# A transformer layer on eight cores: a second plain FFN pair, 23 bias copies instead of 128, and an FFN end without GpSimd arithmetic

### Which function is being tuned?

```python
def half_ffn(x, pre_g, post_g, w_gate, w_up, w_down):   # D = 1024, DFF = 2816
    h = rmsnorm(x, pre_g)
    return x + 0.5 * rmsnorm((silu(h @ w_gate) * (h @ w_up)) @ w_down, post_g)

def layer_prompt(x, p, rel_bias):
    x = half_ffn(x, ...ffn1...)
    h = rmsnorm(x, p['mix_pre_g'])
    qa, ka, va, logf, qb, kb, vb, ga, gb = in_projection(h, p['w_in'], p['b_f'])
    o_a = fox_prompt(qa, ka, va, logf)                    # causal, 8 heads, decay
    for g, (window, dil) in enumerate(DIL_PAIRS):         # 3 groups of 4 heads
        ... dilated_prompt(..., group_bias(rel_bias, g, window, dil), window, dil)
    o_b = combine_groups(parts, x.dtype)
    x = merge_branches(x, o_a, o_b, ga, gb, ...)
    return half_ffn(x, ...ffn2...), ...
```

### What was edited?

It makes five edits. Pair 1 is plain like pair 0 (`PLAIN = 2`), and norms and block differences stand later, within pair 1. The bias products stand at the start of TensorE's queue, in seven places of six banks, with their constants loaded first; ScalarE reads them after the first squares. The vectors are copied 23 times in DRAM, and row p is read from copy p // 8 + p % 8. The copies of the sample caches go out in six pieces. At the FFN's end VectorE does all eight row tiles and the sums of squares (`mix_tree`), ScalarE scales all eight tiles, GpSimd none; the second half's last products go ahead of the reading of their banks.

```diff
+PLAIN = 2
+COPIES = 16 + 8 - 1
...
-    s = [("start",)]
+    ahead = lambda step: [("ahead", step)]
+    bias = [("bias", n) for n in range(len(BIAS_PIECES) + 1)]
+    s = [("start",)] + sum((ahead(step) for step in bias), [])
...
-    s += [("pre_square", 0), ("pre_square", 1)]
+    s += [("pre_square", 0), ("pre_square", 1)] + bias
...
-    s += [("gate1", 0, 0), ("up1", 0, 0), ("pre_sum", 0), ("pre_sum", 1), ("gate_scale", 0, 0), ("up_scale", 0, 0)]
-    s += [("bias", n) for n in range(len(BIAS_PIECES) + 1)]
-    s += [("gate1", 1, 0), ("norm", 0), ("up1", 1, 0), ("norm", 1), ("gate_scale", 1, 0), ("up_scale", 1, 0)]
-    s += [("pre_sum", 2), ("pre_sum", 3), ("gate1", 0, 1), ("norm", 2), ("up1", 0, 1), ("norm", 3)]
-    s += [("gate_scale", 0, 1), ("up_scale", 0, 1), ("t_sum", 1), ("gate1", 1, 1), ("t_sum", 3), ("t_sum", 2), ("t_split", 1)]
-    s += [("up1", 1, 1), ("b_split", 1), ("gate_scale", 1, 1), ("up_scale", 1, 1)]
+    scale = lambda f, half: [("gate_scale", f, half), ("up_scale", f, half)]
+    s += [("gate1", 0, 0), ("up1", 0, 0), ("pre_sum", 0), ("pre_sum", 1)] + scale(0, 0) + [("gate1", 1, 0), ("up1", 1, 0)]
+    s += scale(1, 0) + [("pre_sum", 2), ("pre_sum", 3), ("gate1", 0, 1), ("norm", 0), ("up1", 0, 1), ("norm", 1)] + scale(0, 1)
+    s += [("gate1", 1, 1), ("norm", 2), ("up1", 1, 1), ("norm", 3)] + scale(1, 1)
...
-    first = both(0)
-    s += first[:2] + [("t_sum", 4), ("t_split", 2), ("t_split", 3)] + first[2:] + [("t_split", 4), ("b_split", 2), ("b_split", 3)]
-
+    s += both(0)
+    s += [("gate1", 2, 0), ("up1", 2, 0)] + scale(2, 0) + [("gate1", 3, 0), ("up1", 3, 0)] + scale(3, 0)
+    s += [("gate1", 2, 1), ("t_sum", 1), ("up1", 2, 1)] + scale(2, 1) + [("t_sum", 3), ("t_sum", 2), ("t_split", 1)]
+    s += [("gate1", 3, 1), ("b_split", 1), ("up1", 3, 1)] + scale(3, 1)
+    first = both(1)
+    s += first[:2] + [("t_sum", 4)] + first[2:4] + [("t_split", 2)] + first[4:7] + [("t_split", 3)] + first[7:11] + [("t_split", 4)]
+    s += first[11:]
+    s += [("b_split", 2), ("b_split", 3)]
-    for i in range(1, FFN_ITERS):
-        s += win("gate", i) + (both(i - 1) if 1 < i < last else []) + win("up", i)
+    for i in range(PLAIN, FFN_ITERS):
+        s += win("gate", i) + (both(i - 1) if PLAIN < i < last else []) + win("up", i)
...
-    s += one[:2] + [("post_sum", 0)] + one[2:4] + [("post_sum", 1), ("post_row", 0)] + two[:1] + [("post_row", 1)] + two[1:2]
-    s += [("mix_high", 0)] + two[2:4] + [("mix_high", 1)] + one[4:] + two[4:5] + [("mix_square", 0)] + two[5:6]
-    s += [("mix_square", 1)] + two[6:]
-    s += ahead(ka(0)[0]) + [("post_sum", 2), ("post_sum", 3)] + ahead(ka(1)[0]) + [("post_row", 2), ("post_row", 3)]
-    s += [("mix_sum", 0), ("mix_sum", 1)] + ahead(ka(2)[0]) + [("mix_row", 0), ("mix_row", 1)] + ahead(ka(3)[0])
...
+    s += one[:2] + pair("post_sum", 0) + one[2:4] + pair("post_row", 0) + all_ahead(two[:4])
+    s += one[4:6] + [("mix_high", 0)] + one[6:] + [("mix_high", 1)] + all_ahead(two[4:])
+    s += two[:4] + [("mix_square", 0)] + two[4:6] + ahead(ka(0)[0]) + two[6:] + [("mix_square", 1)] + pair("mix_tree", 0)
+    s += ahead(ka(1)[0]) + pair("post_sum", 2) + pair("mix_sum", 0) + pair("post_row", 2) + ahead(ka(2)[0]) + pair("mix_row", 0)
...
-            bank = 6 + step[1] % 2
+            bank = (3, 4, 5, 6, 7, 2, 5)[step[1]]
...
-            dve.wait_ge(post_sq, KD * (q // 2 + 1))
-            for k in range(DVE_TILES):
-                last = dve.scalar_tensor_tensor(out=acc[:, k, quarter(q)], in0=acc[:, k, quarter(q)], scalar=gains[:, 1, k:k + 1],
-                                                in1=rinv[:, q % 2, :], op0=ALU.mult, op1=ALU.mult)
-            last.then_inc(post_normed, 1)
+            dve.wait_ge(post_scaled, KD * (q // 2 + 1))
+            part = acc[:, :, quarter(q)]
+            dve.tensor_tensor(part, part, rinv[:, q % 2:q % 2 + 1, :].broadcast_to([P, KD, QUART]), ALU.mult
+                              ).then_inc(post_normed, 1)
...
-        def pool_mix_squares(pool, q):
-
-            pool.wait_ge(squares, 4 + q + 1)
+        def dve_mix_tree(dve, q):
+
+            dve.wait_ge(squares, 4 + q + 1)
...
-                src = bass.AP(bias_rows[g], hd * P * wide + at, [[wide - 1, P], [1, w]])
+                src = bass.AP(bias_rows[g], hd * COPIES * wide + at, [[wide - 8, P // 8], [wide - 1, 8], [1, w]])
...
                     if step[1] == 1:
-                        for n, (g, c0, c1) in enumerate(BIAS_PIECES):
-                            pool.dma_start(sel_c[n], ...)
...
+                    act.wait_ge(mm_done, PRODUCTS["bias", len(BIAS_PIECES)].n + 1)
...
-                    if m >= DVE_TILES:
-                        act.activation(acc[:, m, cs], acc[:, m, cs], ACT.Copy, scale=gains[:, 1, m:m + 1]
-                                       ).then_inc(post_scaled, 1)
+                    act.activation(acc[:, m, cs], acc[:, m, cs], ACT.Copy, scale=gains[:, 1, m:m + 1]).then_inc(post_scaled, 1)
```

More of the change, by code:

```diff
@@ L55 @@
 MORE_RAW, MORE_SPLIT = 5, 4
-AHEAD = 5
+LOOK_AHEAD = 5
 SCALE = HD ** -0.5
@@ L160, in schedule @@
     ka = lambda p: [("key", "a", p, 0, part) for part in range(2)]
     va = lambda n: [("value", "a", n, t) for t in range(KD)]
+    all_ahead = lambda steps: sum((ahead(step) for step in steps), [])
+    pair = lambda name, q: [(name, q), (name, q + 1)]
     one, two = down(last - 1, 0), down(last, 0)
@@ L164, in schedule @@
     one, two = down(last - 1, 1), down(last, 1)
-    s += one[:2] + [("post_sum", 0)] + one[2:4] + [("post_sum", 1), ("post_row", 0)] + two[:1] + [("post_row", 1)] + two[1:2]
-    s += [("mix_high", 0)] + two[2:4] + [("mix_high", 1)] + one[4:] + two[4:5] + [("mix_square", 0)] + two[5:6]
-    s += [("mix_square", 1)] + two[6:]
-    s += ahead(ka(0)[0]) + [("post_sum", 2), ("post_sum", 3)] + ahead(ka(1)[0]) + [("post_row", 2), ("post_row", 3)]
-    s += [("mix_sum", 0), ("mix_sum", 1)] + ahead(ka(2)[0]) + [("mix_row", 0), ("mix_row", 1)] + ahead(ka(3)[0])
-    s += [ka(0)[0], ("mix_high", 2)] + ahead(va(0)[0]) + [ka(1)[0], ("mix_high", 3)] + ahead(va(0)[1]) + [ka(2)[0], ka(3)[0]]
-    s += va(0)[:3] + [("mix_square", 2)] + va(0)[3:4] + [("mix_square", 3), ("forget", 0)] + va(1)[:4]
-    s += [("mix_sum", 2), ("mix_sum", 3), ("mix_row", 2), ("mix_row", 3), ("forget", 1)]
+    s += one[:2] + pair("post_sum", 0) + one[2:4] + pair("post_row", 0) + all_ahead(two[:4])
+    s += one[4:6] + [("mix_high", 0)] + one[6:] + [("mix_high", 1)] + all_ahead(two[4:])
+    s += two[:4] + [("mix_square", 0)] + two[4:6] + ahead(ka(0)[0]) + two[6:] + [("mix_square", 1)] + pair("mix_tree", 0)
+    s += ahead(ka(1)[0]) + pair("post_sum", 2) + pair("mix_sum", 0) + pair("post_row", 2) + ahead(ka(2)[0]) + pair("mix_row", 0)
+    s += ahead(ka(3)[0]) + [ka(0)[0], ka(1)[0], ("mix_high", 2)] + ahead(va(0)[0]) + [("mix_high", 3)] + ahead(va(0)[1])
+    s += [ka(2)[0], ka(3)[0]] + va(0)[:3] + [("mix_square", 2), ("mix_tree", 2)] + va(0)[3:4] + [("mix_square", 3), ("mix_tree", 3)]
+    s += [("forget", 0)] + va(1)[:4] + pair("mix_sum", 2) + pair("mix_row", 2) + [("forget", 1)]
     kb = lambda pair: [("key", "b", pair, g, part) for g in range(3) for part in range(len(K_PARTS[g]))]
@@ L253 @@
 SCHEDULE = schedule()
+AHEAD = {step[1] for step in SCHEDULE if step[0] == "ahead"}
 VALUE_COL = {("a", n): COL_VA + 256 * n for n in range(2)}
@@ L349, in plan @@
         if step[0] in ("gate1", "up1"):
-            bank = 4 * step[2] + 2 * step[1] + (step[0] == "up1")
+            bank = 4 * step[2] + 2 * (step[1] % 2) + (step[0] == "up1")
         elif step[0] == "bias":
-            bank = 6 + step[1] % 2
+            bank = (3, 4, 5, 6, 7, 2, 5)[step[1]]
         elif step[0] == "pre_sum":
@@ L372, in plan @@
             turn += 1
-        follows = step[0] == "win" and step[3] > 3 or step[0] == "down1" and step[1] == FFN_ITERS - 1
+        follows = step == ("bias", len(BIAS_PIECES)) or step[0] == "win" and step[3] > 3 or step[0] == "down1" and step[1] == FFN_ITERS - 1
         before = None if follows else user.get(bank)
@@ L481, in splits_at @@
             first_use.setdefault(n, i)
-    key = lambda step: ("ahead", step) if ("ahead", step) in SCHEDULE else step
+    key = lambda step: ("ahead", step) if step in AHEAD else step
     at, place = {("pre_high", 0): [0], ("pre_square", 0): [1], ("pre_square", 2): [2]}, 0
@@ L494, in splits_at @@
         else:
-            place = max(place, first_use[n - AHEAD], first_use[WIDE_FROM])
+            place = max(place, first_use[n - LOOK_AHEAD], first_use[WIDE_FROM])
         at.setdefault(key(steps[place]), []).append(u.n)
@@ L678, in build @@
         bias_vec = [nc.dram_tensor(f"bias_vec{g}", [HPG, SPAN[g] + P], F32) for g in range(3)]
-        bias_rows = [nc.dram_tensor(f"bias_rows{g}", [HPG, P, SPAN[g] + P], F32) for g in range(3)]
+        bias_rows = [nc.dram_tensor(f"bias_rows{g}", [HPG, COPIES, SPAN[g] + P], F32) for g in range(3)]
         x_keep = nc.dram_tensor("x_keep", [P, KD, NO], F32).ap()
```

(104 more changed lines are left out.)

8 lines of the change are left out of this document (removed).

### Where does the old version spend its time?

How to read it: one execution, slowest core, us unless ns; L and a number is a source line. 1 busy time by engine, 2 the same in 40 slices (tenths; PEclk the granted TensorE clock), 3 DMA queues, 4 the chain that set the end, 5 groups by cost and what they waited for, 6 DMA issues and landing times. The chain is left out here.

```text
span 1457.4 us, 17488 instructions; the slowest of 8 cores (1437.4 to 1457.4 us)
## 1 busy us (share of the span) xinstructions
PE 1262.3 (87%) x6550; PEld 1062.1 (73%) x6550; DVE 814.8 (56%) x1274; ACT 543.9 (37%) x1000; POOL 325.0 (22%) x316
## 2 busy tenths in 40 slices
PE   3577899899989899989989668889999798888997
PEld 2355677677767687768777558768898686778997
DVE  6584445445545455456546884455543485467874
ACT  3434331313222131213224434444333343466773
POOL 3601231222313131312321243100001243040100
PEclk9688899999999999999999889889999687588999
DMA  6210120202021221202035112221222672564882
GB/s 190 58 58 15 58 80 30 87 29 73 30 87 30 86 75 47 72 32 87 29 129 178 41 58 59 83 80 49 78 66 82 210 215 57 178 213 158 286 270 80
DMA packets 46046, 139.34 MB, mean 96 GB/s; under 512 B 10385, under 2 KB 14170, under 8 KB 44900
## 3 DMA queue, kind: packets, MB, share of 16 engines
q1 hardware_dynamic: 31568, 111.17, 23.2%
q0 software_dynamic: 8976, 15.75, 3.7%
q10 hardware_dynamic: 5420, 11.31, 2.6%
HBM read 135.79 MB, written 9.78 MB: 100 GB/s over the span
## 5 line engine op out<-in xcount | busy, mean ns | idle before, releaser
L746 DVE TENSOR_TENSOR w_lo<-w_raw,w_hi 128x1024 fp32r<-128x1024 f32 (+2 forms) x247 | 259.8, 1067 | 149.0 <-ACT w_hi L738 146.6
L738 ACT ACTIVATE w_hi<-w_raw 128x1024 fp32r<-128x1024 f32 (+2 forms) x247 | 213.5, 883 | 149.6 <-PE ps L821 87.3
L819 PE MATMUL ps<-h,w_hi 128*128 128x512 f32 (+3 forms) x480 | 196.9, 410 | 68.5 <-DVE w_lo L746 48.6
L821 PE MATMUL ps<-h,w_lo 128*128 128x512 f32 (+3 forms) x480 | 192.7, 402 | 0.0
L820 PE MATMUL ps<-h,w_hi 128*128 128x512 f32 (+3 forms) x480 | 192.7, 401 | 0.0
L819 PEld LDWEIGHTS ps<-h,w_hi 128*128 128x128 f32 x480 | 95.9, 200 | 95.9 <-DVE w_lo L746 55.4
L746 DVE TENSOR_TENSOR w_lo<-factor_sums,w_hi 128x512 fp32r<-128x512 f32 x80 | 55.3, 691 | 181.8 <-ACT w_hi L738 181.5
L851 PE MATMUL ps<-block,w_hi 128*128 128x512 f32 x320 | 127.2, 398 | 11.7 <-DVE product_sums L973 11.6
L853 PE MATMUL ps<-block,w_lo 128*128 128x512 f32 x320 | 126.6, 396 | 0.0
L852 PE MATMUL ps<-block,w_hi 128*128 128x512 f32 x320 | 126.1, 394 | 0.0
L738 ACT ACTIVATE w_hi<-factor_sums 128x512 fp32r<-128x512 f32 x80 | 49.3, 626 | 197.2 <-PE ps L821 97.8
(11 more groups left out here) (367 smaller groups left out, 2691.0 us busy)
## 6 DMA issues: line engine op xcount, KB each, us to landing
w_raw<-w_chunks SPq DMA_DIRECT2D x203, 512.0 KB, 4.8
x_again<-x_t ACTq DMA_DIRECT2D x4, 1024.0 KB, 8.6
x_quarter<-x_t ACTq DMA_DIRECT2D x3, 1024.0 KB, 15.9
bias_rows<-bias_vec POOLq DMA_DIRECT2D x3, 1024.0 KB, 23.3
w_raw<-w_chunks SPq DMA_DIRECT2D x8, 384.0 KB, 4.7
bias<-bias_rows POOLq DMA_DIRECT2D x8, 256.0 KB, 4.9
cache_rows<-cache_b ACTq DMA_DIRECT2D x4, 384.0 KB, 4.4
bias<-bias_rows POOLq DMA_DIRECT2D x8, 160.0 KB, 4.2
```

Source lines behind the costliest of these rows:

```text
L738: last = act.activation(dst(hi_of), src, ACT.Copy)
L746: last = dve.tensor_tensor(dst(lo_of), src, dst(hi_of).bitcast(F32), ALU.subtract)
L819: pe.matmul(out, hi, r_hi, start=(first and n == 0), stop=False, skip_group_check=not (first and end))
L821: last = pe.matmul(out, lo, r_hi, start=False, stop=(end and n == tiles - 1), skip_group_check=not (first and end))
```

### How long did it take before?

| | us |
|---|---|
| median of 3 runs | 1459.81 (1452.28 to 1497.41) |
| profiled execution, its own time | 1459.42 |
| span of its slowest core (8 cores: 1437.4 to 1457.4) | 1457.4 |
| TensorE busy | 1262.3 (87%) |
| VectorE busy | 814.8 (56%) |
| ScalarE busy | 543.9 (37%) |
| GpSimd busy | 325.0 (22%) |

### What was expected?

Where the change acts, the order of work was taken to bind, not TensorE's speed. 1459.8 us less 28 (start), 8 (FFN's end) and 1 (fewer bias copies) gave about 1423 us, 8 in 10 between 1405 and 1446.

### Did it help?

New time over old: 0.9615, so faster.

The changed kernel takes 1400.6 us (median of 4 runs, 1400.58 to 1406.43) beside 1460.0 us: a ratio of 0.9615, 95% interval 0.9574 to 0.9655. The profiled execution took 1400.58 us; its slowest core's span is 1398.8 us (8 cores: 1384.3 to 1398.8). Where a kernel's list of runs holds disturbed ones, its ratio leaves them out.

What follows compares the result with a forecast made beforehand.

Steps and rivals of the forecast that it cites:

- the three terms of its sum: Savings taken from 1459.8 us: 28 us at the start, 8 at the FFN's end, 1 from fewer bias copies.
- The FFN's end: The keys' chunk split before the second half's banks are read: 8 us of the 13.1 us TensorE waits there.
- the start: Before 180 us: 28 us less, from bias products run early and a second plain pair, net of added matmuls and waits.
- Fewer copies: Bias vectors copied in 23 rows instead of 128 may free weight loads: 1 us.
- full stages with little to gain: Full stages leave TensorE little to gain: 335 matmuls take 77.82 us, 0.232 us each.
- the products' own 8 us: At the start, bias matmuls of 1.67, 4.85 and 1.44 us leave the path, run while TensorE waits for x.
- The 2 us for fewer matmuls at the half clock: At the start, restarts at the half clock lose 2 us less.
- the cover expected of the second plain pair: At the start, norms and block differences get cover: 16 of 19.5 + 6.6 us back, against 5.6 us of matmuls.
- VectorE's added 12 us: At the FFN's end, moving everything to VectorE adds about 12 us there and removes about as much slowing.
- The other side: VectorE's extra 12 us and ScalarE's scalings become TensorE waits; second plain pair only moves waits, costing 5.6 us: 1470 us.

### Why was the prediction too cautious?

The forecast was 1423 us, 8 in 10 between 1405 and 1446, with 0.64 on faster by over 2%. The kernel takes 1400.6 us: below that range, right in its direction, and 22 us off in size. Each of the three terms of its sum was mis-sized. The largest part of the measured gain, 24 to 27 of 59 us, is one that the forecast gave 1 us: the traffic of the bias copies (on the mean core 14 to 21 of 50 us, level with the 18 of the FFN's end). The FFN's end came out 11 us above its term and the start 15 us below; that these two nearly cancel, and that the sum is only 22 us off, is luck.

- **Fewer copies, forecast 1 us: 24 to 27 us (14 to 21 on the mean core).** With 23 copies alone, the kernel before fell from 1460.1 to 1435.8 us; with 128 copies put back, the changed kernel rose from 1400.6 to 1427.9 us. A copy transfer of 1 MB takes 18 to 24 us to land, weight chunks requested beside it land after 11.4 to 14.3 us (3.4 to 7.2 us beside a transfer of 184 KB), TensorE waits up to 7 us for the split chunk, and its clock is at the lower level, 1.2 GHz, for some us behind the wait. The step that failed was to call the FFN's windows full stages with little to gain, on one stretch of 80 us (320 to 400 us), and to put the copies at 1 us with no row behind it. That stretch has a single wait of over 1 us on its core (1.3 us); in all its windows this core waits 26.3 us for split weights. The page before had the numbers: 23.3 us for a copy transfer beside 4.8 us for a weight chunk, and 35.5 us of waits for split weights beside the 13.1 us at the FFN's end. The mean DMA load does not show the cost: from 250 to 700 us it is 0.18 before and after, as four busy engines of 16 are a small mean. The Trainium skill, "DMA: Bandwidth & Descriptors", section "Queues, rings and completion order", says that each DMA engine takes turns between the queues that have work, packet by packet; the late chunks here agree with that. That the copy holds four of the 16 engines is read from the packets; no run changed it.
- **The start, forecast 28 us: 13 us, of which 6.5 are the copies'.** Moving the bias products to the front took away what it was to take away, the 14.5 us of waiting for their banks, and with one plain pair (the changed kernel otherwise) the start takes 242.6 us, 9.8 us less than in the kernel before with 23 copies. But the forecast also counted the products' own 8 us as hidden behind the wait for x, and they are not: their constants land only at 23.8 us, so they run from 23.8 to 33.1 us and push the first gate product from 24.6 to about 33 us. The 2 us for fewer matmuls at the half clock did not come either: in the start some 45 matmuls of 512 columns run at the lower level, 1.2 GHz, in both kernels. And the cover expected of the second plain pair, 16 us of waiting for 5.6 us of matmuls, is 3.4 us for 6.5: without it the start is 3.2 us shorter, and the kernel takes 1396.8 to 1403.1 us. TensorE waits for VectorE, and in VectorE's order two norms stand ahead of the last scaling of pair 0. Timeline of VectorE in the changed kernel, core 6:

```profile
83.74 3.25 DVE L1055 SCALAR_TENSOR_TENSOR h_scaled<-x_quarter,gains_c,rinv_columns 128x256 f32<-128x256 f32 x8
86.91 1.22 DVE L754 TENSOR_TENSOR w_lo<-w_raw,w_hi 128x1024 fp32r<-128x1024 f32 x1
88.04 3.25 DVE L1055 SCALAR_TENSOR_TENSOR h_scaled<-x_quarter,gains_c,rinv_columns 128x256 f32<-128x256 f32 x8
91.21 0.68 DVE L2248 TENSOR_TENSOR gate_f<-ps,rinv_columns 128x512 f32<-128x512 f32 x1
93.98 0.69 DVE L2265 TENSOR_TENSOR u_f<-ps,gate_f 128x512 f32<-128x512 f32 x1 [2.09 <-issue]
95.37 0.69 DVE L2267 TENSOR_TENSOR h<-u_f,h 128x512 fp32r<-128x512 f32 x1 [0.69 <-ACT h L2030]
```

  TensorE, done with its products at 81 us, starts the down products at 96.2 us; a plain pair behind them cannot cover what stands ahead of them. That moving these norms would end the wait is read from the order; no run moved them alone.
- **The FFN's end, forecast 8 us: 19 us.** The mechanism was right (the keys' chunk is split, and the last products run, before their banks are read), the size was not. The forecast gave 8 us of the 13.1 us that TensorE waits for that chunk; the whole wait went, and the one for the diagonals of the norm fell from 8.3 to 1.9 us. With the whole end put back the kernel took 1419.7 us, 19 us more. With only GpSimd's arithmetic put back in the new order it took 1413.5 us (median), and the stretch lost 7.4 us of its 19.4. The forecast took VectorE's added 12 us and the slowing that goes away for a draw. They are not: VectorE's busy time in the stretch fell by 11 us. One operation over eight tiles takes 2.28 us, five operations over one tile each take 2.06 us together, or 8.44 us while GpSimd works. The Trainium skill, "SBUF — State Buffer", section "Who interferes with whom", calls the port pair of VectorE and GpSimd an exclusive lock, also for a VectorE operation with two SBUF inputs against a GpSimd operation that reads SBUF; the trace agrees, as four of the five take 2.07 us, one for each GpSimd operation, and the fifth 0.47 us, as alone.
- **Gains in the windows not in the forecast, about 8 us.** Of the windows' 22.7 us the copies explain 14.3. Of the other 8.4, 6.1 are waits and 2.3 are matmuls at the lower clock. Most of it is one wait of 6.3 us (4.8 to 6.7 by core) behind the first sample cache's transfer, which the changed kernel does not have. With the caches in three transfers again no wait came back (1401.3 us), so the cut in six is not what removed it; what did is not shown.
- **The other side** (VectorE, nearly full from 800 to 880 us, turns its extra work into waits of TensorE, 1470 us in all) did not come. VectorE was not that full, 65 of these 80 us, and its work in the stretch fell. Just behind the stretch TensorE waits 7.6 us for split weights where it waited 5.3 before; the rest of the program takes 563.8 us, as before.

By stretches of the profiled executions: copies 20.8, bias products at the front 9.8, the FFN's end 19.4, windows otherwise 8.4, less 3.2 for the second plain pair, makes 55.2 us, the difference of the cores' means. The slowest core won 59 us: the windows differ from core to core before (437.4 to 453.9 us) and hardly after (422.9 to 424.1), and the rest of the program, which the change leaves alone, differs by 14 us in both kernels and so also decides which core is last.

### What carries over to other kernels?

A transfer that nothing waits for is not free: look at how long it takes to land and at how long the loads issued beside it do, and not at the mean DMA load. A constant that is only shifted from row to row needs few copies: two strides read 128 rows from 23. And before adding work as cover, look at which engine's order ends the wait; here it was VectorE's by the timeline, and the cover stood behind it.

### What did the runs show that I had not expected?

- A copy within DRAM of 1 MB, with 4 heads as its slowest dimension, takes 18 to 24 us to land, and a weight chunk of 512 KB beside it up to 14.3 us, while the DMA engines' mean load in the windows is about 0.2; for some 5 us of it just four of the 16 engines are at work.
- Nine small transfers that GpSimd issues by 7.8 us, behind 4 MB of x on other queues, are all there only at 23.8 us.
- Help can cost: with three of eight tiles and the sums of squares on GpSimd the FFN's end takes 156.8 us, with none of it there 149.4 us. Beside GpSimd each VectorE operation takes as long as one of GpSimd's, 2.07 us instead of 0.47.
- A wait costs more than its length: in the windows of the kernel before TensorE waited 15.6 us longer than after, and its 1,800 matmuls took 7.1 us longer too, at the lower clock behind the waits.
